# Gate and up packets as 16 matmuls instead of 24, with the two parts added on VectorE

## The chip, the cores and the metric

One of the eight cores of a Trainium2 chip runs the whole program. The metric is device microseconds of one execution. TensorE (PE) does the matmuls, VectorE (DVE), ScalarE (ACT) and GpSimd (POOL) the rest, and SyncE (SP) issues the stream of weights.

## The reference, cut to what matters

Two transformer-like blocks on 256 tokens of width 1024, batch 1. Four times in the first block there is a feed-forward part with 2816 inner features:

```python
def swiglu(h, w_gate, w_up, w_down):
    return (jax.nn.silu(h @ w_gate) * (h @ w_up)) @ w_down

for i in range(DEPTH):                      # DEPTH = 2
    x = x + 0.5 * swiglu(rmsnorm(x, ffn1_norm[i]), ffn1_w_gate[i], ffn1_w_up[i], ffn1_w_down[i])
    ...                                     # gated linear attention, or stick-breaking attention
    x = x + 0.5 * swiglu(rmsnorm(x, ffn2_norm[i]), ffn2_w_gate[i], ffn2_w_up[i], ffn2_w_down[i])
```

The second block (a state space branch, an mLSTM branch and a lookup among 16384 small experts) follows; the change doesn't touch it. All inputs are float32.

## The kernel before, in words

Every float32 operand is split into a high part, rounded to a shorter type (fp32r), and a low part, the rest. A product is the sum of three matmuls: high weights with high x, high weights with low x, low weights with high x (`matmul3`, L168 to L170).

The weights come as one stream of packets of 128x1024 values, 512 KB each. SP loads a packet into one of 6 raw buffers, ScalarE copies its high part into one of 4 split buffers (`refill`, L202; it waits until PE has done the packet four before), GpSimd subtracts to get the low part (`low_parts`, L442) and PE waits for that (`lo_done`). SP's next load into the raw buffer waits for the same `lo_done`.

`feed_forward` is one of the four feed-forward stages. The inner features are cut into 22 tiles of 128 (f). Each tile has a gate packet, an up packet and a down packet; each packet holds 8 chunks of 128 and costs 24 matmuls of 256 columns. PE's order is: gate 0, the norm's sum (L255, 8 float32 matmuls with 256 columns), up 0, gate 1, up 1, down 0, then a loop over f = 2 to 21 with gate f, up f, down f-1, and at last down 21. The sums of a gate tile lie in the first 256 columns of PSUM bank 4 or 5, those of an up tile in bank 6 or 7 (by the parity of f), those of the down projection in banks 0 to 3.

For each tile VectorE multiplies the gate sums by the token's reciprocal norm `rstd` into `gate_t` (L617); ScalarE makes Silu of it (L588); VectorE scales the up sums (L621), multiplies both (L625), copies the high part (L627) and subtracts for the low part (L629), which sets `h_ready`. The down packet of the tile waits for `h_ready`. ScalarE's order in a tile is: refill behind the gate packet, Silu, refill behind the up packet, refill behind the down packet. Before the first tile, VectorE takes a reciprocal (L271) to make `rstd`.

Of the kernel before, what the change touches and what calls it, by code (L numbers as in the profile page):

```python
# [11 lines left out]
ALU = mybir.AluOpType  # L12
AX_X = mybir.AxisListType.X
# [4 lines left out]
DC = D // P  # L18
SEQ = 256
# [124 lines left out]
def bcast(ap, n):  # L144

    return ap.unsqueeze(1).to_broadcast([ap.shape[0], n, ap.shape[1]])
# [5 lines left out]
def raw_slot(k, n):  # L152
    return k.raw[:, n % RAW, :]


def parts_of(k, n):

    return k.split[:, n % SPLIT, 0, :], k.split[:, n % SPLIT, 1, :]
# [7 lines left out]
def matmul3(pe, out, w_hi, w_lo, x_hi, x_lo, start, stop, **kw):  # L166

    pe.matmul(out, w_hi, x_hi, start=start, stop=False, **kw)  # L168
    pe.matmul(out, w_hi, x_lo, start=False, stop=False, **kw)  # L169
    return pe.matmul(out, w_lo, x_hi, start=False, stop=stop, **kw)  # L170
# [61 lines left out]
def norm_act(k, act, r, x, gain, T=SEQ, t0=0, between=lambda: None):  # L232

    made, k.x_made = k.x_made, [None] * DC
    for c in range(DC if gain is not None else 0):
        if made[c]:

            act.wait_ge(*made[c])
        g = k.small["gains"][:, gain * DC + c:gain * DC + c + 1]
        act.activation(k.xs[:, 0, c, t0:t0 + T], x[:, c, :], ACT.Copy, scale=g).then_inc(k.xh_ready, 1)  # L240
    between()
    for h in range(2):
        act.activation(k.sq[:, 4 * h:4 * h + 4, 0:T], x[:, 4 * h:4 * h + 4, :], ACT.Square).then_inc(k.sq_ready, 1)
    if r is None:
        return

    act.wait_ge(k.ss_ready, r + 1)
    act.activation(k.rms[:, 0:T], k.ps[:, 7, 0:T], ACT.Sqrt, bias=k.eps, scale=1.0 / D).then_inc(k.rms_ready, 1)
# [314 lines left out]
def feed_forward(k, block, q, gain, packet):  # L563

    x = k.x[:, :, META:TOK]
    r, e = k.norms, k.early
    k.norms += 1
    k.early += 1

    gate_ps, up_ps = [k.ps[:, 4 + b, 0:SEQ] for b in range(2)], [k.ps[:, 6 + b, 0:SEQ] for b in range(2)]  # L570
    y = k.ps[:, 0:4, :]
    base = FT * q

    @block.scalar
    def _(act):
        def first_parts():

            if packet == 0:
                for n in range(SPLIT):
                    act.wait_ge(k.landed[n], 16)  # L580
                    act.activation(parts_of(k, n)[0], raw_slot(k, n), ACT.Copy).then_inc(k.hi_done, 1)

        norm_act(k, act, r, x, gain, between=first_parts)

        def one(b, f):

            act.wait_ge(k.gate_ready, f)
            act.activation(k.gate_s[:, b, :], k.gate_t[:, b, :], ACT.Silu).then_inc(k.silu_ready, 1)  # L588

        refill(k, act, packet)  # L590
        one(0, base + 1)
        refill(k, act, packet + 1)
        refill(k, act, packet + 2)
        one(1, base + 2)
        refill(k, act, packet + 3)
        refill(k, act, packet + 4)
        with act.Fori(0, (FT - 2) // 4) as i:
            for j in range(4):
                n = packet + 5 + 3 * j
                refill(k, act, n, i)  # L600
                one(j % 2, i * 4 + (base + 3 + j))
                refill(k, act, n + 1, i)
                refill(k, act, n + 2, i)
        refill(k, act, packet + 3 * FT - 1)

    @block.vector
    def _(dve):
        norm_low(k, dve, e, x, gain)
        norm_rstd(k, dve, r)

        def one(b, f, n_gate, n_up, first=False):

            dve.wait_ge(k.tile_done, n_gate)

            if not first:
                dve.wait_ge(k.silu_ready, f - 2)
            dve.tensor_tensor(k.gate_t[:, b, :], gate_ps[b], k.rstd[:, 0:SEQ], ALU.mult).then_inc(k.gate_ready, 1)  # L617
            dve.wait_ge(k.tile_done, n_up)

            up = k.sq[:, b, 0:SEQ]  # L620
            dve.tensor_tensor(up, up_ps[b], k.rstd[:, 0:SEQ], ALU.mult).then_inc(k.up_made, 1)  # L621
            dve.wait_ge(k.up_made, f)
            dve.wait_ge(k.silu_ready, f)
            h, hh, hl = k.gate_s[:, b, :], k.h[:, b, 0, :], k.h[:, b, 1, :]
            dve.tensor_tensor(h, h, up, ALU.mult).then_inc(k.h_made, 1)  # L625
            dve.wait_ge(k.h_made, f)
            dve.tensor_copy(hh, h).then_inc(k.h_high, 1)  # L627
            dve.wait_ge(k.h_high, f)
            dve.tensor_tensor(hl, h, hh.bitcast(F32), ALU.subtract).then_inc(k.h_ready, 1)  # L629

        one(0, base + 1, packet + 1, packet + 2, first=True)
        one(1, base + 2, packet + 3, packet + 4, first=True)
        with dve.Fori(0, (FT - 2) // 4) as i:
            for j in range(4):
                n = packet + 5 + 3 * j
                one(j % 2, i * 4 + (base + 3 + j), i * BODY + (n + 1), i * BODY + (n + 2))
        dve.wait_ge(k.tile_done, packet + 3 * FT)
        for b in range(4):
            xb = x[:, 2 * b:2 * b + 2, :]
            dve.scalar_tensor_tensor(out=xb, in0=y[:, b, :].rearrange("p (a t) -> p a t", a=2), scalar=0.5, in1=xb,  # L640
                                     op0=ALU.mult, op1=ALU.add).then_inc(k.x_added, 1)

    @block.tensor
    def _(pe):
        def half(w, b, n, wait, first=False):

            pe.wait_ge(k.lo_done, wait)
            hi, lo = (p.rearrange("p (c m) -> p c m", c=DC) for p in parts_of(k, n))
            for c in range(DC):
                if first:  # L650

                    pe.wait_ge(k.xl_ready, DC * e + c + 1)
                last = matmul3(pe, (gate_ps, up_ps)[w][b], hi[:, c, :], lo[:, c, :],
                               k.xs[:, 0, c, 0:SEQ], k.xs[:, 1, c, 0:SEQ], c == 0, c == DC - 1)
            last.then_inc(k.tile_done, 1)

        def down(b, n, wait, f, stop=False):

            pe.wait_ge(k.h_ready, f)
            pe.wait_ge(k.lo_done, wait)  # L660
            hi, lo = parts_of(k, n)
            for c in range(DC):
                last = matmul3(pe, y[:, c // 2, (c % 2) * SEQ:(c % 2 + 1) * SEQ], hi[:, c * P:(c + 1) * P],
                               lo[:, c * P:(c + 1) * P], k.h[:, b, 0, :], k.h[:, b, 1, :], False, stop,
                               skip_group_check=True)
            last.then_inc(k.tile_done, 1)

        half(0, 0, packet, packet + 1, first=True)
        for b in range(4):

            pe.matmul(y[:, b, :], k.zero_bf[:, 0:P], k.zero_bf, start=True, stop=False, skip_group_check=True)
        norm_pe(k, pe, r)
        half(1, 0, packet + 1, packet + 2)
        half(0, 1, packet + 2, packet + 3)

        pe.wait_ge(k.rms_ready, r + 1)
        half(1, 1, packet + 3, packet + 4)
        down(0, packet + 4, packet + 5, base + 1)
        with pe.Fori(0, (FT - 2) // 4) as i:
            for j in range(4):  # L680
                n = packet + 5 + 3 * j

                pe.wait_ge(k.h_ready, i * 4 + (base + 1 + j))
                half(0, j % 2, n, i * BODY + (n + 1))
                half(1, j % 2, n + 1, i * BODY + (n + 2))
                down((1 + j) % 2, n + 2, i * BODY + (n + 3), i * 4 + (base + 2 + j))
        n = packet + 3 * FT - 1
        down((FT - 1) % 2, n, n + 1, base + FT, stop=True)
        keep_warm(k, pe, WARM)

    k.x_made = [(k.x_added, 4 * q + c // 2 + 1) for c in range(DC)]
# [1656 lines left out]
def name_semaphores(k, sem):  # L2348

    (k.lo_done, k.xl_ready, k.tile_done, k.hi_done, k.xh_ready, k.sq_ready, k.ss_ready,  # L2350
     k.rms_ready, k.turned, k.col_ss, k.col_rms, k.dve_emptied, k.act_emptied, k.x_in,
     k.consts_made, k.small_in, k.gate_ready, k.silu_ready, k.up_made, k.h_made, k.h_high,
     k.h_ready, k.x_added, k.mix_ready, k.gains_made, k.eps_part, k.var_made, k.sig_made,
     k.rows_in, k.keys_in, k.stored) = (
        sem(n) for n in """lo_done xl_ready tile_done hi_done xh_ready sq_ready ss_ready rms_ready turned
        col_ss col_rms dve_emptied act_emptied x_in consts_made small_in gate_ready
        silu_ready up_made h_made h_high h_ready x_added mix_ready gains_made
        eps_part var_made sig_made rows_in keys_in stored""".split())

# [26 lines left out]
def build_program(nc, ins, out, upto=99, probe=None):  # L2386
    with ExitStack() as ctx:
# [60 lines left out]
        if upto >= 3:  # L2448
            feed_forward(k, block, 1, GAIN["ffn2_0"], AT["ffn1"])
# [149 lines left out]
```

## Time and profile before

| what | us |
|---|---|
| median of three runs | 2089.28 (2086.47 to 2091.18) |
| the profiled execution, as timed | 2085.14 |
| its span in the trace | 2083.4 |
| PE busy, share of the span | 92% |
| VectorE, ScalarE, GpSimd busy | 59%, 45%, 61% |

The span is that of one execution from first to last instruction; the time has 1.7 us more around it. The four feed-forward stages lie at about 15 to 210, 340 to 540, 540 to 740 and 893 to 1095 us. A PE that is busy is not PE at its peak: the records of matmuls overlap, and their pitch is read from start to start.

### The profile page before, as it was taken

How to read it: one execution, taken by the hardware profiler on the slowest of the kernel's cores; microseconds unless marked ns; L12 is line 12 of the kernel's file. 1: busy time of each engine (PE TensorE's matmuls, PEld its weight loads, DVE VectorE, ACT ScalarE, POOL GpSimd, SP SyncE). 2: the span in 40 equal slices, each digit the busy share in tenths (PEclk: the TensorE clock that was granted, in tenths of full speed). 3: DMA queues.
4: the chain of work that ended last, by engine and by line, in shares of the span. 5: the costliest groups of instructions: out<-in, count | busy, mean ns of one | idle time of the engine just before them, and what ended most of it. 6: DMA issues, size and time to landing. Idle time of an engine off the chain costs nothing.

```text
span 2083.4 us, 32846 instructions
## 1 busy us (share of the span) xinstructions
PE 1918.1 (92%) x11729; PEld 1497.1 (72%) x11740; DVE 1224.8 (59%) x2351; ACT 938.8 (45%) x1740; POOL 1269.4 (61%) x724
## 2 busy tenths in 40 slices
PE   8999999999999999999999999898997887878777
PEld 7999888999999997799998886796542232222222
DVE  4444454444544475644456784629777667667764
ACT  4444544444444454644447433345444445444443
POOL 7888555888688865178885961267643443443342
PEclk9999999999999999999999999999999999999999
DMA  7666443656466644056663441258999999999996
GB/s 239 183 182 183 130 141 112 182 184 185 147 187 184 182 151 142 23 160 183 184 186 110 117 141 40 81 152 322 420 422 421 421 421 421 421 421 422 419 420 290
DMA packets 98127, 486.13 MB, mean 233 GB/s; under 512 B 11872, under 2 KB 12896, under 8 KB 65008
## 3 DMA queue, kind: packets, MB, share of 16 engines
q1 hardware_dynamic: 60304, 213.30, 34.2%
q0 software_dynamic: 36864, 268.45, 31.1%
q10 hardware_dynamic: 864, 3.15, 0.4%
q8 instruction: 56, 0.92, 0.2%
q14 instruction: 39, 0.32, 0.0%
HBM read 483.81 MB, written 1.05 MB: 233 GB/s over the span
## 4 chain that ended last, share of the span: by engine, by line
PE 69%; DMA 15%; DVE 8%; ACT 4%; issue 2%; POOL 1%; DVEq 0%; ACTq 0%; POOLq 0%
PE ps L168 18%; PE ps L170 17%; PE ps L169 17%; DMA arena<-uv_tab,arena 15%; PE ps L2151 9%; DVE arena L2309 2%; ACT arena L2066 1%; PE ps L216 1%; PE ps L255 1%; DVE h L629 1%; PE ps L1432 1%; POOL arena L2201 1%; PE ps L1802 1%; ACT arena L2062 0%; PE ps L1421 0%
## 5 line engine op out<-in xcount | busy, mean ns | idle before, releaser
L442 POOL TENSOR_TENSOR split<-raw,split 128x1024 fp32r<-128x1024 f32 x364 | 877.0, 2412 | 410.0 <-ACT split L202 401.2
L202 ACT ACTIVATE split<-raw 128x1024 fp32r<-128x1024 f32 x398 | 421.2, 1059 | 651.3 <-PE ps L170 649.6
L168 PE MATMUL ps<-xs,split 128*128 128x256 f32 (+1 forms) x2384 | 682.3, 286 | 3.4 <-DVE xs L926 1.2
L169 PE MATMUL ps<-xs,split 128*128 128x256 f32 (+1 forms) x2384 | 672.5, 282 | 0.0
L170 PE MATMUL ps<-xs,split 128*128 128x256 f32 (+1 forms) x2384 | 672.3, 282 | 0.0
L2151 PE MATMUL ps<-arena 128*128 128x512 f32 x1024 | 502.8, 624 | 115.8 <-ACT arena L2066 115.6
L2151 PEld LDWEIGHTS ps<-arena 128*128 128x128 f32 x1024 | 181.9, 193 | 427.4 <-ACT arena L2066 275.6
L2201 POOL DMA_INDIRECT arena<-uv_tab,arena x256 | 270.2, 1056 | 355.1 <-PE ps L2151 329.3
L168 PEld LDWEIGHTS ps<-xs,split 128*128 128x128 f32 x2384 | 451.9, 190 | 22.7 <-issue 14.6
L170 PEld LDWEIGHTS ps<-xs,split 128*128 128x128 f32 x2384 | 452.7, 190 | 0.0
L169 PEld LDWEIGHTS ps<-xs,split 128*128 128x128 f32 x2384 | 450.1, 189 | 2.0 <-issue 1.7
L2309 DVE CUSTOM_DVE_ANT_0 arena<-arena,raw 128x1024 f32<-128x1024 f32 x128 | 156.8, 1225 | 104.9 <-DMA arena<-uv_tab,arena 103.5
L2309 DVE CUSTOM_DVE_ANT_0 arena<-arena 128x1024 f32<-128x1024 f32 x128 | 161.7, 1264 | 86.2 <-DMA arena<-uv_tab,arena 85.4
L629 DVE TENSOR_TENSOR h<-arena,h 128x256 fp32r<-128x256 f32 x88 | 209.2, 2377 | 3.0
L168 PE MATMUL ps<-h,split 128*128 128x256 f32 x704 | 199.4, 283 | 6.4 <-DVE h L629 6.4
L170 PE MATMUL ps<-h,split 128*128 128x256 f32 x704 | 198.9, 283 | 0.0
L169 PE MATMUL ps<-h,split 128*128 128x256 f32 x704 | 198.9, 282 | 0.0
L2058 ACT ACTIVATE arena<-arena 128x1 f32<-128x1 f32 x256 | 51.8, 202 | 316.7 <-DVE arena L2309 315.8
L621 DVE TENSOR_TENSOR arena<-ps,arena 128x256 f32<-128x256 f32 x88 | 37.4, 425 | 191.0 <-PE ps L170 190.6
L168 PEld LDWEIGHTS ps<-h,split 128*128 128x128 f32 x704 | 134.5, 191 | 7.6 <-DVE h L629 7.6
L169 PEld LDWEIGHTS ps<-h,split 128*128 128x128 f32 x704 | 134.5, 191 | 0.0
L170 PEld LDWEIGHTS ps<-h,split 128*128 128x128 f32 x704 | 134.4, 191 | 0.0
(350 smaller groups left out, 1918.3 us busy)
## 6 DMA issues: line engine op xcount, KB each, us to landing
raw<-wstream SPq DMA_DIRECT2D x402, 512.0 KB, 3.6
arena<-uv_tab,arena POOLq DMA_INDIRECT x256
arena<-small SPq DMA_DIRECT2D x1, 1291.0 KB
arena<-xT SPq DMA_DIRECT2D x1, 1024.0 KB, 5.6
arena<-keys ACTq DMA_DIRECT2D x1, 1024.0 KB, 7.0
arena<-rows ACTq DMA_DIRECT2D x1, 512.0 KB, 4.5
raw<-rows ACTq DMA_DIRECT2D x1, 512.0 KB, 7.8
out<-raw ACTq DMA_DIRECT2D x1, 512.0 KB, 7.8
```

The lines of the kernel that those rows point to most:

```text
L168: pe.matmul(out, w_hi, x_hi, start=start, stop=False, **kw)
L169: pe.matmul(out, w_hi, x_lo, start=False, stop=False, **kw)
L170: return pe.matmul(out, w_lo, x_hi, start=False, stop=stop, **kw)
L202: act.activation(parts_of(k, m)[0], raw_slot(k, m), ACT.Copy).then_inc(k.hi_done, 1)
L216: pe.matmul(k.ps[:, bank, lo:512], k.zero_bf[:, 0:P], k.zero_bf[:, lo:512], start=True, stop=True)
L442: pool.tensor_tensor(lo, raw_slot(k, n), hi.bitcast(F32), ALU.subtract).then_inc(k.lo_done, 1)
L621: dve.tensor_tensor(up, up_ps[b], k.rstd[:, 0:SEQ], ALU.mult).then_inc(k.up_made, 1)
L629: dve.tensor_tensor(hl, h, hh.bitcast(F32), ALU.subtract).then_inc(k.h_ready, 1)
L2058: k.act(act.activation(acts[:, b, s:s + 1], dots[:, b, s:s + 1], ACT.Gelu_apprx_tanh))
L2151: last = pe.matmul(ps[:, banks[t][0] + i, :], diag[:, n % 4, :], ring[n % NS][:, D + i * 512:D + (i + 1) * 512], start=False, stop=ends, s ...
L2201: pool.indirect_dma_start(ring[n % NS], None, ins["uv_tab"], bass.IndirectOffsetOnAxis(ap=ids[:, b, s:s + 1], axis=0)).then_inc(k.px_in[n ...
L2309: dve.tensor_tensor_reduce(u, u, ht[t], 1.0, 0.0, ALU.mult, ALU.add, dots[:, b, s:s + 1]).then_inc(k.px_dot, 1)
```

## The change

For the gate and up packets of the feed-forward stages the high weights meet both parts of x in one matmul of 512 columns (the high part in columns 0 to 255 of the PSUM bank, the low part in 256 to 511). The low weights with the high x go on top of the first half, as a matmul of 256 columns. So a packet has 8 matmuls of 512 and 8 of 256 columns. The bank holds two halves that are to be added: VectorE first multiplies all 512 columns by `rstd` in place, waits for that (`gate_sum`, `up_sum`), and then reduces the pairs of columns t and t+256 to 256 columns. The down packets and all other stages stay.

```diff
-    gate_ps, up_ps = [k.ps[:, 4 + b, 0:SEQ] for b in range(2)], [k.ps[:, 6 + b, 0:SEQ] for b in range(2)]
+    gate_ps, up_ps = ([k.ps[:, 4 + 2 * w + b, :].rearrange("p (a t) -> p a t", a=2) for b in range(2)] for w in range(2))
...
-            dve.tensor_tensor(k.gate_t[:, b, :], gate_ps[b], k.rstd[:, 0:SEQ], ALU.mult).then_inc(k.gate_ready, 1)
+            both = gate_ps[b]
+            dve.tensor_tensor(both, both, bcast(k.rstd[:, 0:SEQ], 2), ALU.mult).then_inc(k.gate_sum, 1)
+            dve.wait_ge(k.gate_sum, f)
+            dve.tensor_reduce(k.gate_t[:, b, :], both.rearrange("p a t -> p t a"), AX_X, ALU.add).then_inc(k.gate_ready, 1)
             dve.wait_ge(k.tile_done, n_up)
 
-            up = k.sq[:, b, 0:SEQ]
-            dve.tensor_tensor(up, up_ps[b], k.rstd[:, 0:SEQ], ALU.mult).then_inc(k.up_made, 1)
+            up, both = k.sq[:, b, 0:SEQ], up_ps[b]
+            dve.tensor_tensor(both, both, bcast(k.rstd[:, 0:SEQ], 2), ALU.mult).then_inc(k.up_sum, 1)
+            dve.wait_ge(k.up_sum, f)
+            dve.tensor_reduce(up, both.rearrange("p a t -> p t a"), AX_X, ALU.add).then_inc(k.up_made, 1)
...
-                last = matmul3(pe, (gate_ps, up_ps)[w][b], hi[:, c, :], lo[:, c, :],
-                               k.xs[:, 0, c, 0:SEQ], k.xs[:, 1, c, 0:SEQ], c == 0, c == DC - 1)
+                out = (gate_ps, up_ps)[w][b]
+                pe.matmul(out, hi[:, c, :], k.xs[:, :, c, 0:SEQ], start=(c == 0), stop=False, skip_group_check=True)
+                last = pe.matmul(out[:, 0, :], lo[:, c, :], k.xs[:, 0, c, 0:SEQ], start=False, stop=(c == DC - 1),
+                                 skip_group_check=True)
```

## Rows read from the trace of the kernel before

**Rows 1.** The page: busy times, and the chain that ended last by engine

```profile
PE 1918.1 (92%) x11729; PEld 1497.1 (72%) x11740; DVE 1224.8 (59%) x2351; ACT 938.8 (45%) x1740; POOL 1269.4 (61%) x724
...
PE 69%; DMA 15%; DVE 8%; ACT 4%; issue 2%; POOL 1%; DVEq 0%; ACTq 0%; POOLq 0%
```

**Rows 2.** Windows: stretch, length, busy of each engine, granted clock, DMA

```profile
560.00:728.00 168.00, 168.00 (x1415) 168.00 (x1414) 83.39 (x99) 68.09 (x78) 142.25 (x59) 1.00 0.62 184
```

**Rows 3.** Timeline of PE (start, us, operation), first and last of three unbroken series

```profile
102.59 0.28 PE L168 MATMUL ps<-xs,split 128*128 128x256 f32 x1
...
106.50 0.28 PE L168 MATMUL ps<-xs,split 128*128 128x256 f32 x1
...
791.14 0.39 PE L168 MATMUL ps<-split,xs 128*128 128x512 f32 x1
...
813.17 0.40 PE L170 MATMUL ps<-split,xs 128*128 128x512 f32 x1
...
1127.83 0.29 PE L168 MATMUL ps<-xs,split 128*128 128x272 f32 x1
...
1129.97 0.29 PE L170 MATMUL ps<-xs,split 128*128 128x272 f32 x1
```

**Rows 4.** The chain that ended last, in order of time: a norm's sum

```profile
19.42 3.45 PE ps L255 x16
```

**Rows 5.** Timeline of VectorE behind an up packet in the loop

```profile
99.92 0.42 DVE L621 TENSOR_TENSOR arena<-ps,arena 128x256 f32<-128x256 f32 x1 [2.42 <-PE ps L170]
100.38 0.59 DVE L625 TENSOR_TENSOR arena<-arena 128x256 f32<-128x256 f32 x1
101.00 0.29 DVE L627 CAST h<-arena 128x256 fp32r<-128x256 f32 x1
101.33 2.50 DVE L629 TENSOR_TENSOR h<-arena,h 128x256 fp32r<-128x256 f32 x1
```

**Rows 6.** Timeline of GpSimd in the same stretch

```profile
98.29 2.39 POOL L442 TENSOR_TENSOR split<-raw,split 128x1024 fp32r<-128x1024 f32 x1 [0.53 <-ACT split L202]
101.06 2.50 POOL L442 TENSOR_TENSOR split<-raw,split 128x1024 fp32r<-128x1024 f32 x1 [0.37 <-ACT split L202]
103.93 2.40 POOL L442 TENSOR_TENSOR split<-raw,split 128x1024 fp32r<-128x1024 f32 x1 [0.37 <-ACT split L202]
```

**Rows 7.** Groups of VectorE by form: two operations on 512 columns

```profile
L2257 DVE TENSOR_REDUCE arena<-arena 128x32 f32<-128x512 f32 x15 | 10.3, 686 | 0.5
...
L640 DVE SCALAR_TENSOR_TENSOR arena<-ps,arena 128x512 f32<-128x512 f32 x16 | 9.9, 684 | 12.9 <-PE ps L170 12.9
```

**Rows 8.** Timeline of VectorE, GpSimd and PE at starts of stages

```profile
351.25 1.75 DVE L271 RECIPROCAL arena<-arena 128x256 f32<-128x256 f32 x1 [5.54 <-ACT arena L248]
...
354.98 2.52 DVE L627 CAST h<-arena 128x256 fp32r<-128x256 f32 x1
357.53 2.65 DVE L629 TENSOR_TENSOR h<-arena,h 128x256 fp32r<-128x256 f32 x1
...
357.52 2.38 POOL L442 TENSOR_TENSOR split<-raw,split 128x1024 fp32r<-128x1024 f32 x1 [0.17 <-ACT split L202]
...
557.18 0.43 DVE L629 TENSOR_TENSOR h<-arena,h 128x256 fp32r<-128x256 f32 x1
...
558.71 0.28 PE L168 MATMUL ps<-h,split 128*128 128x256 f32 x1
```

**Rows 9.** Waits of PE (total, times, longest), and two idles in its timeline

```profile
PE ps L168 <- DVE h L629: 6.4, 6, 1.1
...
1337.61 0.79 PE L1894 MATMUL ps<-arena 128*128 128x256 f32 x1 [3.44 <-ACT arena L1620]
...
1767.10 1.95 PE L2151 MATMUL ps<-arena 128*128 128x512 f32 x2 [3.44 <-ACT arena L2066]
```

**Rows 10.** Windows behind these idles; the first number behind POOL's is the granted clock

```profile
1334.00:1338.00 4.00, 0.56 (x2) 0.39 (x2) 2.97 (x7) 2.24 (x5) 0.00 (x0) 0.90 0.00 0
1338.00:1342.00 4.00, 3.78 (x15) 2.44 (x16) 3.07 (x9) 0.89 (x2) 0.00 (x0) 0.67 0.11 43
...
1767.10:1769.10 2.00, 2.00 (x3) 0.97 (x4) 2.00 (x5) 1.86 (x4) 0.00 (x0) 0.54 1.01 422
```

More of the change, by code:

```diff
@@ L2351, in name_semaphores @@
      k.rms_ready, k.turned, k.col_ss, k.col_rms, k.dve_emptied, k.act_emptied, k.x_in,
-     k.consts_made, k.small_in, k.gate_ready, k.silu_ready, k.up_made, k.h_made, k.h_high,
+     k.consts_made, k.small_in, k.gate_sum, k.up_sum, k.gate_ready, k.silu_ready, k.up_made, k.h_made, k.h_high,
      k.h_ready, k.x_added, k.mix_ready, k.gains_made, k.eps_part, k.var_made, k.sig_made,
@@ L2355, in name_semaphores @@
         sem(n) for n in """lo_done xl_ready tile_done hi_done xh_ready sq_ready ss_ready rms_ready turned
-        col_ss col_rms dve_emptied act_emptied x_in consts_made small_in gate_ready
+        col_ss col_rms dve_emptied act_emptied x_in consts_made small_in gate_sum up_sum gate_ready
         silu_ready up_made h_made h_high h_ready x_added mix_ready gains_made
```

## Prediction

> **What bounds the kernel now.** I read the page first: TensorE is busy 92% of the span and the chain that ended last is TensorE's for 69% [rows 1]. The windows say where: in the middle of a feed-forward stage (560 to 728 us) PE and its weight loads are busy in every microsecond, VectorE in half, GpSimd in 85% [rows 2]. So inside the four stages only the matmul stream counts, and the reader should ask at what pitch it runs. The timeline of PE gives it as start to start: 256 columns of xs, 33 steps in 3.91 us, 0.1185 us each; 512 columns, 95 steps in 22.03 us, 0.2319 us; 272 columns, 17 steps in 2.14 us, 0.1259 us [rows 3]. The last two tell that the pitch grows with the columns (0.46 ns a column from 256 to 272, 0.44 from 256 to 512), with only some 5 ns per matmul that don't.
>
> PE waits for h (L629) 6 times, 6.4 us in all, 1.07 each [rows 9]: at the end of each of the four stages, and at the start of the second and the fourth. At a stage's end the last down packet needs the h of the last tile, and only one down packet (2.87 us) lies between. That is the place where a longer VectorE chain can't hide.
>
> **How VectorE, ScalarE and GpSimd interlock.** Take 99.92, when an up packet is done, as zero [rows 5, 6]. ScalarE's refill comes first, then GpSimd's L442 runs 1.14 to 3.64; the L442 behind the down packet begins at 4.01, so that packet ends at 2.87. VectorE: L621 0 to 0.42, L625 from 0.46, L627 from 1.08 in 0.29, L629 from 1.41 to 3.91. L629 needs 0.43 when it isn't held [rows 8]; here it began 0.27 after L442 did and ended 0.27 after L442's end. L625 also ended 0.29 after the L442 that began at 98.29. L621, which reads PSUM, takes 0.42 in the middle of that L442. So an instruction of VectorE with two SBUF inputs waits out the L442 under way, and the copy L627 does too when it comes second (2.52 us [rows 8]). The Trainium skill, "SBUF — State Buffer", "SBUF: two separate sides", says the same of a shared port pair, locked for a whole instruction; it rules out that the new PSUM instructions are held, and the sum wouldn't change without it.
>
> **The change, part by part.**
>
> *Matmuls.* A gate or up packet had 24 of 256 columns, 24 x 0.1185 = 2.84 us. Now it has 8 of 512 and 8 of 256: 8 x (0.2319 + 0.1185) = 2.80 us. The columns are the same 6144; only 8 matmuls' fixed part goes. Saved: 0.041 us a packet. In the loop there are 20 tiles x 2 packets x 4 stages = 160 packets: -6.5 us. The first four packets of a stage run against VectorE's start and are costed there. Nothing shows a moving operand in two pieces 8 chunks apart; bounds: no gain at all (0), or 512 columns at the 0.216 us of one record of L255, two passes of 256 columns each (16 records for 8 matmuls) [rows 4], which saves 0.17 a packet, 27 us. I take 0.2319: same type, same 128x128 weights, neighbours in the same kernel.
> By the formula of "TensorE: Matmul & The Clock Gate", "Back-to-back issue gap", in the Trainium skill (columns over 2.4 GHz plus 2.5 ns), the packet would save 8 x 2.5 ns, 3.2 us in all; the rows lie above it at both sizes (118.5 against 109, 232 against 216), so the rows decide.
>
> *VectorE.* Each of L617 and L621 (0.42 for 256 columns) becomes a scaling of 512 columns in place and a reduction of 512 to 256, with a wait between (the next instruction follows after some 0.03). For both 512-column operations the nearest rows say 0.69 (L640 from PSUM 684 ns, L2257 a reduction 686 ns) [rows 7]. So 1.41 for 0.42 each, 1.0 more, twice a tile. Unknown is the reduction's read with a step of 256 words in PSUM: from 0.5 (cheaper for half the output) to 1.2 (a read at half rate); I take 0.69. The wait on gate_sum holds back what is behind it on VectorE only: the reduction, then gate_ready and ScalarE's Silu, behind which ScalarE's refill is queued, then L442 and, after lo_done, SP's next transfer.
>
> *Inside the loop.* Zero is again the up packet's end; period 8.47. Scaling and reduction 0 to 1.41; L625 would start at 1.44, but L442 has run since 1.14 and holds it till 3.6; it ends at 3.85 to 3.9. L627 slips in before the next L442 (4.01) and ends at 4.2. L629 is held until 6.5: h at 6.8 instead of 3.9. The gate's pair follows, 6.8 to 8.2, ScalarE's Silu to 8.6, its refill 0.1 late, L442 at 1.23: the same pattern again. The down packet needs h at 8.47: 1.7 us to spare. Refill and L442 feed a packet three packets ahead, so 0.1 or 0.5 us there is covered. Cost in the loop: 0, as long as L629 isn't held by a third L442.
>
> *Stage ends, four times.* Nothing covers h here: h at 6.8 against PE free at 2.87, a wait of 3.9 where there was 1.07 [rows 9]. +2.85 each, +11.4 us.
> And the clock: both PE idles of 3.44 us were followed by a low granted clock, 0.54 in the 2 us behind the one, and 0.67 in 1338 to 1342 behind the other [rows 9, 10]; those are means of the full level (2.4 GHz) and the half one (1.2). The idle of 3.9 is longer than both. A mean of 0.90 over 1334 to 1338 and of 0.67 over the next 4 us makes 0.8 + 2.6 us at half clock, of which some 3.0 after the idle's end at 1337.61; so 1.5 us of work was lost, and by the 0.54 (1.84 of 2 us at half clock, and still going) rather more. I take 1.6 x 4 = +6.4 us (bounds 0 and 7).
>
> *Stage starts.* rstd is ready late (351.25 + 1.75 = 353.00 [rows 8]), so PE soon waits for VectorE. Two pairs then take 353.04 to 355.89 instead of to 354.0. Gate_ready comes 1.0 later, so Silu, the refill and the second L442 too: it would start at 355.94, and L625 at 355.92. Who is first is open, as it is for L629 and the third L442 (before: 357.53 against 357.52, and L629 lost, h at 360.18). h falls at 359.1 with luck, 361.3 to 361.7 without. So -1.1 to +1.5 in the second and fourth stage. In the first and third L629 was not held: h came at 557.61, 1.1 before the first down packet (558.71 [rows 8]); the same sums give +0.2 to +2.7. I take +0.3 and +1.7: twice each, +4 us (bounds -2 and +8).
>
> **Sum.** -6.5 + 11.4 + 6.4 + 4 = +15.3 us. The profiled execution took 2085.14 (span 2083.4 and 1.7 around it), so 2100.4 in its terms. The three timed runs have a median of 2089.28, 4.1 above it; forecast there 2104 to 2105, 0.7% slower; I give 2104.
>
> **Rivals.**
> 1. *Weight loads set the pitch (faster), 0.12.* If the 0.1185 were what a weight load needs and a 512-column matmul hides more of it, the pair would run near the 0.324 that L255's rate gives (0.216 + 0.108), 0.25 us less a packet, 40 us in all; less the 22 us above, -18: 2071. For it: L255 does show 512 columns in 0.216. Against it: the pitch rose at once from 256 to 272 columns, and the 512-column rows have 0.2319. It decides from a packet of 2.70 us down (0.14 x 160 = 22), and by more than 4.2 us from 2.68. "TensorE: Matmul & The Clock Gate", in "Back-to-back issue gap", says that the spacing is set by load and matmul together, the rule that speaks for this rival.
> 2. *A third L442 holds L629 in the loop (much slower), 0.17.* If the reduction takes 1.2, or L627 loses its 0.1 us race at 4.01, L629 can start after the L442 at 6.8 and h comes at 9.3 to 9.5, 0.9 us too late. PE's stall then gives VectorE time, so not each tile: in every second of 80 some 36 us, 2140; in every fifth 2119.
> 3. *The clock holds and the starts are won, 0.16.* -6.5 + 11.4 + 0 - 0..2: +3 to +5, 2092 to 2094. Against it: both idles of 3.44 lost the clock.
> Forecast (2096 to 2112): 0.55.
>
> **How the numbers follow.** 0.2% (4.2 us) is about what a measurement of this kernel tells from no change. Faster: rival 1, 0.11 after its weaker forms. Same: half of rival 3 and the weak forms of rival 1, 0.10. Slower: 0.79. The range leaves out rival 1 and the worst of rival 2: 2091 to 2132; the likeliest case's own is 2096 to 2112.
>
> **What would show it.** PE timeline: 512-column matmuls 0.232 apart and a packet of 2.80 (2.68 or less: rival 1). VectorE: two new operations of 0.69 each; L625 and L629 both near 2.4 in the loop; no PE wait for L629 in the loop (waits of 0.9 there: rival 2). At 4 stage ends a PE idle of 3.9 with a granted clock of 0.50 behind it. Idles for L629 at all four starts, 0.2 to 2.7 us. Wrong would make me: a reduction well off 0.69, or a pitch that isn't a matter of columns.

## The result and the profile after

The changed kernel takes 2106.93 us (median of 4 runs, 2105.88 to 2109.08) against 2087.88 us before, measured beside it: ratio 1.0095, 95% interval 1.0081 to 1.0109. It is 19 us slower; the forecast was 15. Its profiled execution took 2109.08 us, with a span of 2107.3.

Two lines of the page of the changed kernel: its busy times, and the chain that ended last by engine.

```profile
PE 1928.2 (92%) x10321; PEld 1444.0 (69%) x10332; DVE 1542.8 (73%) x2527; ACT 942.9 (45%) x1740; POOL 1262.7 (60%) x724
...
PE 69%; DMA 14%; DVE 10%; ACT 4%; issue 2%; POOL 1%; DVEq 0%; ACTq 0%; POOLq 0%
```

Against [rows 1] PE has 1408 matmuls less, and VectorE is busy for 318 us more. VectorE's share of the last chain grew from 8% to 10%, which is all that these two lines show of the cause. The list of PE's waits (total, times, longest) names it:

```profile
PE ps L168 <- DVE h L634: 23.9, 8, 3.9
```

Before it was 6.4 us in 6 waits [rows 9]. In the numbering of the changed kernel the product L625 is L630, the copy L627 is L632 and the subtraction L629 is L634. The new scalings are L618 and L624, the new reductions L620 and L626.

In the loop, the timelines of PE, VectorE and GpSimd of the changed kernel:

```profile
96.94 0.40 PE L659 MATMUL ps<-xs,split 128*128 128x512 f32 x1
97.17 0.28 PE L660 MATMUL ps<-xs,split 128*128 128x256 f32 x1
...
102.52 0.28 PE L168 MATMUL ps<-h,split 128*128 128x256 f32 x1
...
105.39 0.40 PE L659 MATMUL ps<-xs,split 128*128 128x512 f32 x1
...
94.27 0.70 DVE L624 TENSOR_TENSOR ps<-ps,arena 128x512 f32<-128x512 f32 x1 [0.41 <-PE ps L660]
95.01 0.69 DVE L626 TENSOR_REDUCE arena<-ps 128x256 f32<-128x512 f32 x1
95.73 2.36 DVE L630 TENSOR_TENSOR arena<-arena 128x256 f32<-128x256 f32 x1
98.13 0.29 DVE L632 CAST h<-arena 128x256 fp32r<-128x256 f32 x1
98.45 2.52 DVE L634 TENSOR_TENSOR h<-arena,h 128x256 fp32r<-128x256 f32 x1
100.89 0.69 DVE L618 TENSOR_TENSOR ps<-ps,arena 128x512 f32<-128x512 f32 x1
...
95.41 2.40 POOL L442 TENSOR_TENSOR split<-raw,split 128x1024 fp32r<-128x1024 f32 x1 [0.40 <-ACT split L202]
98.28 2.41 POOL L442 TENSOR_TENSOR split<-raw,split 128x1024 fp32r<-128x1024 f32 x1 [0.47 <-ACT split L202]
```

Two packets, 96.94 to 102.52, take 5.58 us, so 2.79 each, and a down packet 2.87; a tile takes 8.45 instead of 8.56. The two new operations take 0.70 and 0.69 us. L630 starts 0.3 us into one L442 and is held (kept from finishing) to its end at 97.8; the copy slips in between; L634 is held by the next L442 and ends at 100.97, 6.70 us after the up packet (94.27). It was 3.91 us before [rows 5]. PE needs h at 102.52, so in the loop it waits nowhere.

It waits where the loop ends and where it starts. The last tile of the first stage, and the first of the second one:

```profile
204.08 0.70 DVE L624 TENSOR_TENSOR ps<-ps,arena 128x512 f32<-128x512 f32 x1 [0.42 <-PE ps L660]
...
208.24 2.45 DVE L634 TENSOR_TENSOR h<-arena,h 128x256 fp32r<-128x256 f32 x1
...
210.75 0.56 PE L168 MATMUL ps<-h,split 128*128 128x256 f32 x1 [3.85 <-DVE h L634]
...
361.14 0.43 DVE L630 TENSOR_TENSOR arena<-arena 128x256 f32<-128x256 f32 x1
361.60 2.38 DVE L632 CAST h<-arena 128x256 fp32r<-128x256 f32 x1
364.01 2.46 DVE L634 TENSOR_TENSOR h<-arena,h 128x256 fp32r<-128x256 f32 x1
...
366.52 0.39 PE L168 MATMUL ps<-h,split 128*128 128x256 f32 x1 [2.12 <-DVE h L634]
...
361.25 4.93 POOL L442 TENSOR_TENSOR split<-raw,split 128x1024 fp32r<-128x1024 f32 x2 [1.30 <-ACT split L202]
```

At the start L630 was 0.11 us ahead of the L442 and wasn't held; L632 and L634 were, by two L442 in a row. All four starts are like this, with a wait of 2.12 us each; the ends have 3.85 to 3.92.

The windows of the changed kernel (the number behind POOL's is the granted clock) behind the end of the first stage, and 4 us each behind its four starts:

```profile
211.00:213.00 2.00, 2.00 (x10) 2.00 (x11) 0.00 (x0) 0.00 (x0) 0.00 (x0) 0.50 0.50 162
213.00:215.00 2.00, 2.00 (x15) 2.00 (x14) 0.00 (x0) 0.00 (x0) 0.00 (x0) 0.70 0.25 100
...
33.40:37.40 4.00, 4.00 (x21) 4.00 (x22) 3.86 (x6) 1.36 (x2) 1.25 (x1) 0.59 0.55 165
366.50:370.50 4.00, 3.98 (x23) 3.98 (x24) 3.86 (x6) 1.36 (x2) 1.23 (x1) 0.66 0.51 173
570.60:574.60 4.00, 4.00 (x30) 3.87 (x31) 3.86 (x6) 2.20 (x3) 1.26 (x1) 1.00 0.55 172
930.50:934.50 4.00, 4.00 (x21) 4.00 (x22) 3.86 (x6) 1.37 (x2) 1.27 (x1) 0.57 0.53 170
```

The clock fell to the lower level behind every end (its mean over 4.6 to 4.7 us behind the other three was 0.64, 0.64 and 0.63) and behind three of the four starts. From the starts of PE's matmuls each stage can be cut into four parts. The last one ends where PE goes on to the matmuls behind the stage (`keep_warm`, L216). The four stages in order, and the change summed over them:

| part of a stage | before, us | after, us | change |
|---|---|---|---|
| first gate matmul to first down packet (waits at the start) | 15.81, 17.16, 15.98, 17.16 | 17.89, 18.14, 17.99, 18.14 | +6.05 |
| first to second down packet | 8.56, 8.65, 8.56, 8.65 | 10.01, 10.07, 8.57, 10.04 | +4.27 |
| second to 21st down packet (19 tiles) | 162.64 each | 160.48 each | -8.64 |
| from there to the first matmul behind the last one | 7.35, 7.29, 7.29, 7.29 | 11.58, 11.55, 11.57, 11.65 | +17.13 |
| sum | | | +18.81 |

That is the 19 us. The two profiled spans differ by 23.9; the 5 us beyond the stages lie in the attention between the third and the fourth stage (158.4 to 161.1 us) and behind the last stage (992.1 to 994.7). The first of these stretches took from 158.8 to 160.8 us and the second from 991.4 to 995.6 in the profiled executions below, with the same program in them, so most of it is scatter of single executions.

### The profile page after: what moved, and what is told of

It is laid out like the page before. It is cut to its first block, busy times and chain, and to the rows that moved or that the text cites. A ratio compares the mean times of both kernels' runs of the same rounds, so it can differ in the third digit from the quotient of the medians.

```text
span 2107.3 us, 30206 instructions
## 1 busy us (share of the span) xinstructions
PE 1928.2 (92%) x10321; PEld 1444.0 (69%) x10332; DVE 1542.8 (73%) x2527; ACT 942.9 (45%) x1740; POOL 1262.7 (60%) x724
## 3 DMA queue, kind: packets, MB, share of 16 engines
HBM read 483.81 MB, written 1.05 MB: 230 GB/s over the span
## 4 chain that ended last, share of the span: by engine, by line
PE 69%; DMA 14%; DVE 10%; ACT 4%; issue 2%; POOL 1%; DVEq 0%; ACTq 0%; POOLq 0%
PE ps L659 14%; DMA arena<-uv_tab,arena 14%; PE ps L168 10%; PE ps L170 10%; PE ps L2158 10%; PE ps L169 10%; PE ps L660 7%; DVE arena L2316 2%; ACT arena L2073 1%; PE ps L216 1%; PE ps L255 1%; DVE h L634 1%; PE ps L1439 1%; PE ps L1809 1%; DVE arena L630 1%
## 5 line engine op out<-in xcount | busy, mean ns | idle before, releaser
L442 POOL TENSOR_TENSOR split<-raw,split 128x1024 fp32r<-128x1024 f32 x364 | 875.3, 2408 | 436.1 <-ACT split L202 427.2
L659 PE MATMUL ps<-xs,split 128*128 128x512 f32 x1408 | 496.7, 394 | 1.2 <-POOL split L442 0.9
L660 PE MATMUL ps<-xs,split 128*128 128x256 f32 x1408 | 394.5, 280 | 0.0
L659 PEld LDWEIGHTS ps<-xs,split 128*128 128x128 f32 x1408 | 264.7, 188 | 59.5 <-POOL split L442 2.6
L168 PE MATMUL ps<-xs,split 128*128 128x256 f32 (+1 forms) x976 | 286.7, 294 | 1.8 <-DVE xs L209 1.0
L170 PE MATMUL ps<-xs,split 128*128 128x256 f32 (+1 forms) x976 | 276.5, 283 | 0.0
L169 PE MATMUL ps<-xs,split 128*128 128x256 f32 (+1 forms) x976 | 276.4, 283 | 0.0
L660 PEld LDWEIGHTS ps<-xs,split 128*128 128x128 f32 x1408 | 265.2, 188 | 0.1
L168 PE MATMUL ps<-h,split 128*128 128x256 f32 x704 | 204.2, 290 | 23.9 <-DVE h L634 23.9
L634 DVE TENSOR_TENSOR h<-arena,h 128x256 fp32r<-128x256 f32 x88 | 210.9, 2397 | 3.0
L169 PE MATMUL ps<-h,split 128*128 128x256 f32 x704 | 203.5, 289 | 0.0
L170 PE MATMUL ps<-h,split 128*128 128x256 f32 x704 | 203.3, 289 | 0.0
L168 PEld LDWEIGHTS ps<-xs,split 128*128 128x128 f32 x976 | 186.2, 191 | 19.8 <-issue 15.2
L630 DVE TENSOR_TENSOR arena<-arena 128x256 f32<-128x256 f32 x88 | 188.1, 2138 | 3.0
L169 PEld LDWEIGHTS ps<-xs,split 128*128 128x128 f32 x976 | 185.8, 190 | 2.0 <-issue 1.7
```

What stands on the lines that cost most here:

```text
L442: pool.tensor_tensor(lo, raw_slot(k, n), hi.bitcast(F32), ALU.subtract).then_inc(k.lo_done, 1)
L659: pe.matmul(out, hi[:, c, :], k.xs[:, :, c, 0:SEQ], start=(c == 0), stop=False, skip_group_check=True)
L660: last = pe.matmul(out[:, 0, :], lo[:, c, :], k.xs[:, 0, c, 0:SEQ], start=False, stop=(c == DC - 1), skip_group_check=True)
```

## The experiments

All are measured beside the kernel before on their own chip, and compared by their ratio to it (with its 95% interval). Stretches of a stage are read as in the table above.

**Dummy matmuls in the waits.** Does the clock cost what the sum says?

```diff
-        def down(b, n, wait, f, stop=False):
+        def down(b, n, wait, f, stop=False, warm=0):
+            for _ in range(warm):
+                pe.matmul(y[:, 3, :], k.zero_bf[:, 0:P], k.zero_bf, start=False, stop=False, skip_group_check=True)
             pe.wait_ge(k.h_ready, f)
...
-        down(0, packet + 4, packet + 5, base + 1)
+        down(0, packet + 4, packet + 5, base + 1, warm=8)
...
-        down((FT - 1) % 2, n, n + 1, base + FT, stop=True)
+        down((FT - 1) % 2, n, n + 1, base + FT, stop=True, warm=16)
```

> The changed kernel with dummy matmuls of zeros (512 columns, added to the down sums, so the values stay) put in front of the first and the last down packet of each stage: 8 at the start, 16 at the end, about 0.22 us each, which fills most of the 2.1 and 3.9 us in which PE waits for h. Theory A (the clock falls behind these waits and costs some 1.45 us at each of the 4 ends and 3 of the 4 starts): the waits stay as long, the granted clock stays at 1.00 behind them, and about 10 us come back, 2097 us. Rival B (what is lost behind a wait isn't the clock, but the chain itself): no gain, 2107 us or a little more.

Measured: 2096.45 us, ratio 1.0049 (1.0032 to 1.0066). About 10 us came back, as theory A says. PE's timeline and a window of this kernel:

```profile
205.26 3.63 PE L667 MATMUL ps<-zero_bf 128*128 128x512 bf16 x16
209.27 0.39 PE L168 MATMUL ps<-h,split 128*128 128x256 f32 x1 [0.38 <-DVE h L634]
...
209.00:213.00 4.00, 3.73 (x28) 3.33 (x29) 0.77 (x2) 0.56 (x1) 0.00 (x0) 1.00 0.41 152
```

The last down packet still starts 6.88 us behind the one before it, as in the changed kernel (6.87): h is as late as it was. But from its first to its last matmul the packet takes 2.86 us (209.27 to 212.13) and not 4.36 (210.75 to 215.11). So of the 4.3 us that an end costs more, some 1.5 are the clock and 2.8 the wait.

**VectorE's part alone.**

```diff
-                pe.matmul(out, hi[:, c, :], k.xs[:, :, c, 0:SEQ], start=(c == 0), stop=False, skip_group_check=True)
+                for a in range(2):
+                    pe.matmul(out[:, a, :], hi[:, c, :], k.xs[:, a, c, 0:SEQ], start=(c == 0 and a == 0), stop=False,
+                              skip_group_check=True)
```

> VectorE's part alone: the scaling and the reduction stay, but the packet has 24 matmuls of 256 columns again (high x low into the second half of the bank). Theory A: loop period 8.56 instead of 8.45 us a tile, the waits for h and the low clock behind them as in the changed kernel; about 8.6 us slower than it, 2115 to 2116 us, which is 28 us over the kernel before. Rival B (the matmuls of 512 columns bring nothing, the period fell for another reason): 2107 us.

Measured: 2116.92 us, ratio 1.0148 (1.0132 to 1.0165). 19 tiles take 162.64 us again, to the hundredth what they took before, and h is waited for 8 times as in the changed kernel (23.5 us). The gain in the loop belongs to the matmuls. The loss at the ends needs VectorE's longer chain; for the starts see the next experiment. Three of this execution's ends ran their whole last packet at the lower clock and lost 2.2 us each to it, not 1.5:

```profile
549.10:554.00 4.90, 4.90 (x23) 4.90 (x24) 0.00 (x0) 0.00 (x0) 0.00 (x0) 0.50 0.40 115
```

**The matmul part alone.** The second half of the bank (high weights with low x) is computed and left out of the result.

```diff
-            both = gate_ps[b]
-            dve.tensor_tensor(both, both, bcast(k.rstd[:, 0:SEQ], 2), ALU.mult).then_inc(k.gate_sum, 1)
-            dve.wait_ge(k.gate_sum, f)
-            dve.tensor_reduce(k.gate_t[:, b, :], both.rearrange("p a t -> p t a"), AX_X, ALU.add).then_inc(k.gate_ready, 1)
+            dve.tensor_tensor(k.gate_t[:, b, :], gate_ps[b][:, 0, :], k.rstd[:, 0:SEQ], ALU.mult).then_inc(k.gate_ready, 1)
...
+            up = k.sq[:, b, 0:SEQ]
+            dve.tensor_tensor(up, up_ps[b][:, 0, :], k.rstd[:, 0:SEQ], ALU.mult).then_inc(k.up_made, 1)
```

> The matmul part alone: 16 matmuls a packet, but VectorE scales only the first half of the bank, as before (the product of high weights and low x of gate and up is computed and left out of the result). Theory A: all of the loss goes with VectorE's longer chain, waits of 1.07 us for h again and no low clock; loop gain of 8.6 us stays: 2088 - 8.6 = 2079 us. Rival B (the new form of the matmuls costs something outside the loop): 2084 us or more.

Measured: 2082.92 us (10 runs, 2079.8 to 2084.64), ratio 0.9987 (0.9977 to 0.9997). The profiled execution, 2079.8, has what theory A says: 160.48 us for 19 tiles, waits of 1.10 to 1.18 us, no low clock behind them. Now all four starts wait, which the expectation had missed: +2.1 us. The start of the third stage in the kernel before (first two rows) and here:

```profile
557.18 0.43 DVE L629 TENSOR_TENSOR h<-arena,h 128x256 fp32r<-128x256 f32 x1
557.21 2.67 POOL L442 TENSOR_TENSOR split<-raw,split 128x1024 fp32r<-128x1024 f32 x1 [0.21 <-ACT split L202]
...
554.02 2.59 DVE L629 TENSOR_TENSOR h<-arena,h 128x256 fp32r<-128x256 f32 x1
551.42 4.91 POOL L442 TENSOR_TENSOR split<-raw,split 128x1024 fp32r<-128x1024 f32 x2 [0.30 <-ACT split L202]
```

Before, L629 started 0.03 us ahead of the L442. With the shorter packets of PE, the refill that waits for one of them ended 0.15 us ahead of L629 and no longer 0.05, and L629 came second. So 2.1 of the changed kernel's 6.05 us at the starts come with the matmuls alone. From the first gate matmul to the last matmul its stages add up to 6.5 us under the kernel before, yet the median is only 2.4 below it. The missing 4 us are taken up in the last experiment.

**The product h through PSUM.** If GpSimd's L442 holds the three operations because they have two inputs in SBUF, then one of them in PSUM frees them.

```diff
-            up, both = k.sq[:, b, 0:SEQ], up_ps[b]
+            up, both = gate_ps[b][:, 0, :], up_ps[b]
...
-            h, hh, hl = k.gate_s[:, b, :], k.h[:, b, 0, :], k.h[:, b, 1, :]
-            dve.tensor_tensor(h, h, up, ALU.mult).then_inc(k.h_made, 1)
+            h, hh, hl = gate_ps[b][:, 1, :], k.h[:, b, 0, :], k.h[:, b, 1, :]
+            dve.tensor_tensor(h, k.gate_s[:, b, :], up, ALU.mult).then_inc(k.h_made, 1)
```

> The changed kernel, but the reduced up sums and the product h lie in PSUM (in the tile's gate bank, which is free then), so that the product, the copy and the subtraction each have one SBUF input at most. Theory A (these three are held by GpSimd's subtraction because of their two SBUF ports, and that makes h late): they take about 0.43 us each, h is ready 2.8 us behind the up packet instead of 6.8, PE waits nowhere for h, the clock stays up: 2088 - 8.6 - 6.4 = 2073 us. Rival B (the chain is long because of the number of its operations, held or not, or PSUM operands are held too): h at 4 to 7 us, 2085 to 2107 us.

Measured: 2070.56 us (2069.87 to 2070.74), ratio 0.9928 (0.9911 to 0.9944). It beats both kernels. VectorE and GpSimd at the end of its first stage:

```profile
200.09 0.70 DVE L624 TENSOR_TENSOR ps<-ps,arena 128x512 f32<-128x512 f32 x1 [1.37 <-PE ps L660]
200.82 0.70 DVE L626 TENSOR_REDUCE ps<-ps 128x256 f32<-128x512 f32 x1
201.56 0.43 DVE L630 TENSOR_TENSOR ps<-arena,ps 128x256 f32<-128x256 f32 x1
202.02 0.42 DVE L632 CAST h<-ps 128x256 fp32r<-128x256 f32 x1
202.48 0.42 DVE L634 TENSOR_TENSOR h<-ps,h 128x256 fp32r<-128x256 f32 x1
...
201.23 2.39 POOL L442 TENSOR_TENSOR split<-raw,split 128x1024 fp32r<-128x1024 f32 x1 [0.32 <-ACT split L202]
```

L630, L632 and L634 run in the middle of an L442 and take 0.43, 0.42 and 0.42 us instead of the 2.36, 0.29 and 2.52 of the changed kernel's loop. None of the 88 of each takes more than 0.43 in this execution. h is ready 2.81 us behind the up packet, where PE comes at 2.87. No wait of PE for h is left in the list, although VectorE does the same number of operations.

**The same in the kernel before, one of the two moves alone, and once more the kernel of e4,** on one chip. The diff of the first:

```diff
-            up = k.sq[:, b, 0:SEQ]
+            up = up_ps[b]
...
-            h, hh, hl = k.gate_s[:, b, :], k.h[:, b, 0, :], k.h[:, b, 1, :]
-            dve.tensor_tensor(h, h, up, ALU.mult).then_inc(k.h_made, 1)
+            h, hh, hl = gate_ps[b], k.h[:, b, 0, :], k.h[:, b, 1, :]
+            dve.tensor_tensor(h, k.gate_s[:, b, :], up, ALU.mult).then_inc(k.h_made, 1)
```

> The kernel before (24 matmuls a packet), with its scaled up sums and the product h in PSUM. Theory A (GpSimd's subtraction holds the three operations): h is ready some 1.8 us behind the up packet, the 6.4 us of PE's waits for h go, the loop stays at 8.56 us: 2085.3 - 6.4 = 2079 us, and e4 stays 8 to 9 us below it. Rival B (the gain of e4 came from somewhere else than these waits): no change, or a gap to e4 well off 8.6 us.

> The kernel of e4 once more, on the same chip as the other two: 0.72% under the kernel before, 2070 us, and 8 to 9 us under e5.

Measured: 2078.51 us, ratio 0.9963 (0.9949 to 0.9977), and 2070.41 us, ratio 0.9927 (0.9914 to 0.9941). The kernel before had 6.4 us of waits of its own to lose, and lost 6.7. The 8.1 us between the two are the worth of the 16 matmuls when nothing takes it back (8.64 in the loops).

The diff of the second, on the changed kernel:

```diff
-            up, both = k.sq[:, b, 0:SEQ], up_ps[b]
+            up, both = gate_ps[b][:, 0, :], up_ps[b]
```

> The changed kernel with only the reduced up sums in PSUM, so that of the three operations the product alone is never held. Theory A with the timing of the races: at a stage's end the product ends at 1.9 us, the copy is held until 3.8, the subtraction starts before GpSimd's next one (4.0) and ends at 4.2 instead of 6.7: a wait of 1.4 us there, with no low clock behind it; at the starts the product had not been held anyway, the waits of 2.1 us and most of their low clock stay. So 4 x (2.5 + 1.45) = 16 us less than the changed kernel, 2089 to 2091 us (0.2% over the kernel before). Rival B (the chain shortens only by the 1.9 us for which the product was held): some 8 to 12 us less, 2093 to 2097 us.

Measured: 2087.66 us (11 runs, 2083.46 to 2093.45), ratio 1.0019 (1.0010 to 1.0028). VectorE, GpSimd and PE at its first stage's end:

```profile
203.83 0.42 DVE L630 TENSOR_TENSOR arena<-arena,ps 128x256 f32<-128x256 f32 x1
204.29 1.75 DVE L632 CAST h<-arena 128x256 fp32r<-128x256 f32 x1
206.07 0.43 DVE L634 TENSOR_TENSOR h<-arena,h 128x256 fp32r<-128x256 f32 x1
...
203.50 2.39 POOL L442 TENSOR_TENSOR split<-raw,split 128x1024 fp32r<-128x1024 f32 x1 [0.30 <-ACT split L202]
206.36 2.39 POOL L442 TENSOR_TENSOR split<-raw,split 128x1024 fp32r<-128x1024 f32 x1 [0.48 <-ACT split L202]
...
206.55 0.39 PE L168 MATMUL ps<-h,split 128*128 128x256 f32 x1 [1.36 <-DVE h L634]
```

With one operation free, a whole L442 fell out of the chain: L632 takes the first one's rest, and L634 starts 0.3 us ahead of the second. The wait is 1.36 us instead of 3.85, 2.5 less, not the 1.9 for which L630 had been held. So these waits come in steps of an L442, as the prediction had reckoned.

**Dummy matmuls at the ends only** (16 before the last down packet, none at the start).

> The changed kernel with dummy matmuls at the four stage ends only (16 before the last down packet). By theory A the low clock behind the ends cost 4 x 1.45 = 5.8 us and that behind the starts, 3 of 4 in the profiled execution, 4.3: 0.95% - 0.28% = 0.67% over the kernel before, about 2099 us. If the starts lose the clock less often than in that one execution, the gap to e1 (0.49%) shrinks.

Measured: 2098.17 us, ratio 1.0051 (1.0033 to 1.0068), within the noise of e1's 1.0049. By these two ratios the ends carry nearly all that the clock costs, but the intervals leave the starts anything from nothing to some 5 us. In this profiled execution all four starts lost the clock (0.58 over 33.2 to 37.2), in e6's only the fourth did, in the changed kernel's three. So the loss behind a wait of 2.0 to 2.1 us differs between executions, and what it costs on average isn't resolved here.

**The matmul part alone, with dummies in its waits** (e3 with `warm=4` at both places).

> e3 (16 matmuls, VectorE as before, the product of high weights and low x left out of the result) with 4 dummy matmuls of zeros in each of its 8 waits of 1.1 us. e3 was 2.4 us under the kernel before where its stages add up to 6.5 us under it. Theory C (in some executions the clock falls behind waits of 1.1 us too): 0.3% under the kernel before, about 2079 us, with the scatter of the runs smaller. Rival D (the missing 4 us lie outside the stages or in the scatter of the kernel's rest): the same as e3, 2082 to 2083 us.

Measured: 2082.89 us (12 runs, 2079.7 to 2085.73), ratio 0.9979 (0.9967 to 0.9991), which overlaps e3's. The interval also holds the 0.3% of theory C, so the times alone decide nothing. But the scatter didn't shrink. In both kernels the longer executions are those with the lower mean granted clock: in e3 0.989 to 0.990 in the three below 2081 us and 0.986 to 0.988 in the seven above; in e7, whose waits are filled, still 0.985 to 0.987 in the six above 2083 us. So a clock lost somewhere seems to belong to the 4 us, and with e7's waits filled it isn't likely to be lost behind these waits. Where it is stays open; the profiled execution was e3's fastest and didn't have it.

## Why the prediction was right

The forecast was +15.3 us with these terms; the stages of the profiled pair give the same terms.

| term | predicted | measured |
|---|---|---|
| packets in the loop (forecast for 160, measured over the 152 of 19 tiles) | -6.5 | -8.6 |
| later h at four ends | +11.4 | +11.1 (2.79 each in the mean) |
| low clock behind them | +6.4 | +6.0 |
| later h at four starts | +4 | +6.05 |
| low clock behind the starts | 0 | +4.3 in this execution |
| sum | +15.3 | +18.8 |

The total was nearer than it would have been by its terms alone: the matmuls gave 2.1 us more than forecast and the starts took 2.05 us more, and the two cancel by luck. What is left is the clock behind the starts.

*Matmuls.* The mechanism held: same columns, fewer fixed parts. A pair of 512 and 256 columns takes 5.58 / 16 = 0.349 us, forecast 0.350; and the packet before cost 2.845, since 8.56 less 2.87 is two of them. The saving is a small difference of two large numbers (0.057 us a packet, not 0.041), so a hundredth of a us in the packets moved it by more than a third. Rival 1, that weight loads set the pitch, would have shown a packet of 2.68 or less; it is 2.79, and e2 gives the old period back by cutting the 512 columns in two.

*VectorE.* 0.70 for the scaling and 0.69 for the reduction, which with its step of 256 words in PSUM took no longer than the 0.686 of the row without one [rows 7]. The order of races in the loop came out as written: L630 held, the copy first by 0.15 us, L634 held, h at 6.70. Rival 2, a third L442, didn't come.

*Ends.* Both numbers of the step stand. e1 gives back the clock's part; e4 and e6 give back the wait's by freeing the operations that were held.

*Starts.* This is the mis-sized term. The three races were left open with a mean of +4 us; one was won (L630) and two lost (L632, L634), the same way at all four starts: h ready 8.2 us after rstd at the second start (358.3 to 366.5). The first down packet came 0.98 us later at the second and fourth start, where +0.3 was taken, and 2.0 to 2.1 at the first and third, where it was +1.7. A mean over races that a program repeats in one pattern is worth little. The clock behind these waits was put at nothing in the sum, and that was not so: in the four profiled executions with waits of 2.0 to 2.1 us it fell behind 10 of 16 (3, 2, 1 and 4 of the changed kernel, e2, e6 and e8). Its mean cost over many executions is not shown. Rival 3, that the clock holds, failed at the ends.

The chain by engine moved by only 2%. The page's group of the down packets' L168 has the 23.9 us of waits, against 6.4 before, but neither the places in a stage nor the clock behind them; the timeline and the windows behind the eight waits have those.

## What to carry to other kernels

A gain of 0.11 us a turn in the engine that bounds a loop is worth its count (76 turns: 8.6 us), while a longer chain beside it is free in the loop and paid in full wherever the loop ends and the cover is gone; cost a change at the first and the last turn of its loop, too. If VectorE works beside a GpSimd that is busy most of the time, give its operations one operand in PSUM: here that took 2 us off two instructions of a tile and made the same change 0.7% faster instead of 1% slower. A wait of TensorE of nearly 4 us is to be priced with the half clock behind it, here 1.4 to 2.2 us of work, and dummy matmuls in the wait brought that back; behind 2 us the same loss may come or not.

## What the runs showed of the hardware

- A copy from SBUF to SBUF of 128x256 took 0.29 us when it came ahead of GpSimd's subtraction, and 1.75 to 2.55 when it came second and was held to that one's end; from PSUM it took 0.42 and was never held (e4). The product and the subtraction, both inputs in SBUF: 0.42 to 0.43 free, up to 2.65 held (rows 8). It goes both ways: the L442 that began 0.03 us behind L629 took 2.67 us against 2.40 in the median, and in e4 none took more than 2.50.
- The reduction that adds columns t and t+256 of a PSUM bank took 0.69 us, as much as one over neighbours in SBUF [rows 7], and the same where its result went to PSUM (0.70).
- Behind PE waits of 3.84 to 3.92 us (the changed kernel and e2) the granted clock fell to its lower level each time, 8 of 8; behind 2.0 to 2.1 us in 10 of 16, in some starts and not in others of one and the same execution; behind 1.05 to 1.4 us (the kernel before, e3, e6) in none of 18.
